# The output projection of blocks 0 to 2 by column halves, between the next block's GLU projections

### What does this kernel compute?

```python
# DMODEL 1024; 8 prompts of 2048 rows, 128 samples of 8 rows; heads 4 x 128; D_FF 2816; CHUNK 64
def _layer(x, p, conf_buf, dn_buf, S, ffn_buf, ...):
    h = _rmsnorm(x, norm_mix_g)
    u = h @ w_in
    c_val, c_gate, qkv, z, b_in, a_in = _split_cols(u)
    conf_out, conf_buf_new = _conformer_conv(c_val, c_gate, conf_buf, ...)   # GLU, causal conv of 31, LayerNorm, swish
    qkv_c, dn_buf_new = _causal_dwconv(qkv, dn_buf, dn_conv_w)               # causal conv of 4
    ...
    o, S_new = _gated_delta_chunked(q, k, v, g, beta, S.astype(jnp.float32))
    o = _rmsnorm(o, dn_norm_g) * jax.nn.silu(z.astype(jnp.float32).reshape(Bn, L, DN_HEADS, DN_HEAD_DIM))
    o = o.reshape(Bn, L, DN_WIDTH).astype(x.dtype)
    x = x + jnp.concatenate([conf_out, o], axis=-1) @ w_out
    up, ffn_buf_new = _causal_dwconv(_rmsnorm(x, norm_ffn_g) @ w_up, ffn_buf, ffn_conv_w, ffn_conv_b)
    gate, val = jnp.split(up, 2, axis=-1)
    x = x + (jax.nn.silu(gate) * val) @ w_down
    x = x + (p @ w_ple) * jax.nn.sigmoid(x @ w_ple_gate)
    return x, conf_buf_new, dn_buf_new, S_new.astype(S.dtype), ffn_buf_new
```

### What was edited?

The output projection of blocks 0, 1 and 2 moves from the end of its block into the next block's projections. It is split by column halves: after GLU units 0 and 1 all tiles get their first 512 columns, after GLU units 2 and 3 the second 512. The last delta transpose of block 0 (`otail`) stands between GLU units 0 and 1. `normf` of tiles 0 and 1 follows the second half of its tile; the transposes (`normb`) of tiles 0 to 3, which stood behind `tail` and the GLU units, now stand behind the q projections 0 to 3, with `normf` of tiles 2 and 3. The weight groups are put in the order of use: wi 0, wo 0, wi 1, wo 1, and then wi 2 to 5. Block 3's own output projection keeps its place and its order of units.

```diff
--- before.py
+++ after.py
@@ -45,11 +45,12 @@
 def weight_groups():
     out = []
     for b in range(len(BLOCKS)):
-        out += [("wi", b, g) for g in (range(6) if b else (2, 3, 4, 5, 0, 1))]
         if b:
+            out += [("wi", b, 0), ("wo", b - 1, 0), ("wi", b, 1), ("wo", b - 1, 1)] + [("wi", b, g) for g in range(2, 6)]
             out += ffn_groups(b - 1)
-        out += [("wo", b, h) for h in range(2)]
-    return out + ffn_groups(LASTB)
+        else:
+            out += [("wi", b, g) for g in (2, 3, 4, 5, 0, 1)]
+    return out + [("wo", LASTB, h) for h in range(2)] + ffn_groups(LASTB)
 
 
 def ffn_groups(b):
@@ -68,14 +69,30 @@
 def projections(b):
 
     yield ("tail", b)
-    for k in range(4 if b else 0):
-        yield ("glu", b, k)
+    after = {}
+    if b:
+        nt = sum(BLOCKS[b - 1])
+        yield ("glu", b, 0)
+        if b == 1:
+            yield ("otail", 0, nt - 1)
+        yield ("glu", b, 1)
+        for t in range(nt):
+            yield ("wout", b - 1, t, 0)
+        for k in (2, 3):
+            yield ("glu", b, k)
+        for t in range(nt):
+            yield ("wout", b - 1, t, 1)
+            if t < 2:
+                yield ("normf", b - 1, t, "ffn")
+        after = {t: [("normb", b - 1, t, "ffn")] + ([("normf", b - 1, t + 2, "ffn")] if t + 2 < nt else []) for t in range(nt)}
     conv = [("cconv", b, k, g) for k in range(4) for g in range(4)] if b else []
     for c in range(16 if b else 12):
         if c < 12:
             yield ("qkv", b, c)
         else:
             yield ("z", b, c - 12)
+        for u in after.get(c, []):
+            yield u
         if 0 < c < 13:
             yield ("qconv", b, c - 1)
         for u in conv[c * 4 // 3:(c + 1) * 4 // 3]:
@@ -209,24 +226,19 @@
     yield ("normb", 0, sum(BLOCKS[0]) - 1, "mix")
     yield ("cols", 2)
     yield ("qh",)
-    left = []
     for b in range(len(BLOCKS)):
         npt, ns = BLOCKS[b]
         nt = npt + ns
         steps = list(delta_steps(b))
         for u in projections(b):
             yield u
-            if left and u[0] in ("tail", "glu"):
-                for v in left.pop(0):
-                    yield v
         if b == LASTP:
             steps += [[("histp", b, kind, g)] for kind in range(2) for g in range((1, 3)[kind])]
         if b == 0:
             dense = beside_first(b)
         else:
             dense = ffn_units(b - 1, norm_units(b + 1) if b < LASTB else [])
-        if b:
-            steps.remove([("otail", b, nt - 1)])
+        steps.remove([("otail", b, nt - 1)])
         total = sum(cols for cols, us in dense)
         put, done, passed = 0, 0, 0
         whole = sum(3 if us[0][0] in ("statesv", "stateso") else 1 for us in steps)
@@ -246,19 +258,15 @@
         if b == 0:
             for t in range(1, nt):
                 yield ("xin", 0, t)
-        for t in range(nt):
-            yield ("wout", b, t)
-            if b == LASTB and t >= 2:
-                yield ("normb", b, t - 2, "ffn")
-            if b == LASTB or t < 2:
-                yield ("normf", b, t, "ffn")
-        if b == LASTB:
-            left = [[("normb", b, t, "ffn")] for t in range(nt - 2, nt)]
-        else:
-            left = [[("normb", b, 0, "ffn"), ("normf", b, 2, "ffn")], [("normb", b, 1, "ffn"), ("normf", b, 3, "ffn")], [("normb", b, 2, "ffn")], [("normb", b, 3, "ffn")]]
-    for us in left:
-        for u in us:
-            yield u
+    nt = sum(BLOCKS[LASTB])
+    for t in range(nt):
+        for h in range(2):
+            yield ("wout", LASTB, t, h)
+        if t >= 2:
+            yield ("normb", LASTB, t - 2, "ffn")
+        yield ("normf", LASTB, t, "ffn")
+    for t in range(nt - 2, nt):
+        yield ("normb", LASTB, t, "ffn")
     for cols, us in ffn_units(LASTB, []):
         for u in us:
             yield u
@@ -945,18 +953,17 @@
                         ins = pe.matmul(os[:, tcols(s4)], lhsT=kdx[g4 // 2][:, (g4 * 4 + s4) % 8, :], rhs=vnew[:, h, :], start=True, stop=True)
                     ins.then_inc(*fills("s", b, t, h, g4))
             elif kind == "wout":
-                t = u[2]
-                if t == 0:
+                t, h = u[2], u[3]
+                if t == 0 and h == 0:
                     pe.wait_ge(*mixed(b))
                 pe.wait_ge(*drained("ot", b, t))
-                for h in range(2):
-                    if t == 0:
-                        weights(("wo", b, h))
-                    o = take("wout", b, t, h)
-                    for kc in range(8):
-                        ins = pe.matmul(o, lhsT=mix(t * 128, t * 128 + 128)[:, kc, :], rhs=wbuf(("wo", b, h))[:, kc, :], start=kc == 0, stop=kc == 7)
-                    ins.then_inc(*fills("wout", b, t, h))
-                    last_of(("wo", b, h), ("wout", b, t, h))
+                if t == 0:
+                    weights(("wo", b, h))
+                o = take("wout", b, t, h)
+                for kc in range(8):
+                    ins = pe.matmul(o, lhsT=mix(t * 128, t * 128 + 128)[:, kc, :], rhs=wbuf(("wo", b, h))[:, kc, :], start=kc == 0, stop=kc == 7)
+                ins.then_inc(*fills("wout", b, t, h))
+                last_of(("wo", b, h), ("wout", b, t, h))
             elif kind == "up":
                 i, q = u[2], u[3]
                 if i == 0 and q == 0:
@@ -1563,12 +1570,11 @@
                 dve.scalar_tensor_tensor(out=mix(t * 128, t * 128 + 128)[:, 4:8, :], in0=bankb("ot", b, t)[:, 0:512].rearrange("p (h i) -> p h i", i=128), scalar=dngT,
                                          in1=sz(t * 128, t * 128 + 128), op0=ALU.mult, op1=ALU.mult).then_inc(*drains("ot", b, t))
             elif kind == "wout":
-                t = u[2]
+                t, h = u[2], u[3]
+                hs = slice(h * 512, (h + 1) * 512)
                 dve.wait_ge(*done("x_in%d" % t, b))
-                for h in range(2):
-                    dve.wait_ge(*filled("wout", b, t, h))
-                    hs = slice(h * 512, (h + 1) * 512)
-                    dve.tensor_tensor(out=xrow(t)[:, hs], in0=xrow(t)[:, hs], in1=bank("wout", b, t, h), op=ALU.add).then_inc(*drains("wout", b, t, h))
+                dve.wait_ge(*filled("wout", b, t, h))
+                dve.tensor_tensor(out=xrow(t)[:, hs], in0=xrow(t)[:, hs], in1=bank("wout", b, t, h), op=ALU.add).then_inc(*drains("wout", b, t, h))
             elif kind == "up":
                 i, q = u[2], u[3]
                 ch = (2 * i, 2 * i + 1, 22 + 2 * i, 23 + 2 * i)[q]
@@ -1814,11 +1820,9 @@
                     pool.wait_ge(*done("on_bf", *((b, t - 1) if t else (b - 1, sum(BLOCKS[b - 1]) - 1))))
                 pw(coef[:, 32:36], coef[:, 36:40], 4).then_inc(*sig("orst", b, t))
             elif kind == "wout":
-                t = u[2]
-                if t == 0:
-                    at_group("wo", b, 0)
-                if t == nt - 1:
-                    at_group("wo", b, 1)
+                t, h = u[2], u[3]
+                if (t == 0) if h == 0 else (t == (nt - 1 if b == LASTB else 0)):
+                    at_group("wo", b, h)
             elif kind == "up":
                 i, q = u[2], u[3]
                 ui = i % 2
```

### What did one profiled run look like?

How to read it: one execution, slowest core, us unless ns; L and a number is a source line. 1 busy time by engine, 2 the same in 40 slices (tenths; PEclk the granted TensorE clock), 3 DMA queues, 4 the chain that set the end, 5 groups by cost and what they waited for, 6 DMA issues and landing times.

```text
span 1711.4 us, 31295 instructions; the slowest of 8 cores (1688.8 to 1711.4 us)
## 1 busy us (share of the span) xinstructions
PE 1433.5 (84%) x9525; PEld 801.6 (47%) x9525; DVE 770.1 (45%) x1383; ACT 597.2 (35%) x1103; POOL 597.6 (35%) x1041
## 2 busy tenths in 40 slices
PE   3877752998989986998989977997898978799995
PEld 2545532444556542444555434554455533355442
DVE  3254555512576634414565454114666515433315
ACT  2542231255434322335444131436444404222204
POOL 2413533274544201663543102543344201343200
PEclk9998976999999988998999988998999989899998
DMA  8332025722544567524444757122343366654361
GB/s 174 65 72 73 8 59 162 151 50 42 92 80 80 129 111 172 99 38 71 89 73 104 156 119 146 30 51 34 73 75 72 57 105 145 133 91 85 69 112 68
DMA packets 39724, 154.54 MB, mean 90 GB/s; under 512 B 4147, under 2 KB 16152, under 8 KB 26719
## 3 DMA queue, kind: packets, MB, share of 16 engines
q0 software_dynamic: 18288, 112.81, 37.1%
q1 hardware_dynamic: 21279, 39.72, 7.4%
HBM read 250.54 MB, written 15.49 MB: 155 GB/s over the span
## 4 chain that ended last, share of the span: by engine, by line
PE 67%; issue 9%; DVE 8%; ACT 6%; DMA 6%; POOL 3%; DVEq 1%; SPq 0%; ACTq 0%; POOLq 0%
PE pb L970 18%; PE pb L1003 8%; PE pb L666 7%; PE pb L746 7%; PE pb L984 6%; DMA xt<-x_p 4%; PE pb L1029 3%; PE pb L651 2%; PE pb L678 2%; PE pb L655 2%; PE pb L841 1%; PE pb L860 1%; POOL small L1653 1%; PE pb L846 1%; PE pb L633 1%
## 5 line engine op out<-in xcount | busy, mean ns | idle before, releaser
L970 PE MATMUL pb<-hTf,wr 128*128 128x512 bf16 x1408 | 341.5, 389 | 4.8 <-DVE rowf L1597 2.3
L970 PEld LDWEIGHTS pb<-hTf,wr 128*128 128x128 bf16 x1408 | 135.2, 100 | 146.3 <-issue 20.6
L1003 PE MATMUL pb<-wr,uniA 128*128 128x512 bf16 x704 | 162.9, 389 | 19.1 <-DVE xt L1615 10.0
L746 PE MATMUL pb<-cbp,dgc 128*128 128x512 bf16 (+2 forms) x620 | 131.1, 350 | 18.8 <-POOL dgc L1766 18.3
L1844 POOL TENSOR_TENSOR dgf<-ident_b,fwT 128x384 bf16<-128x384 bf16 x176 | 142.0, 830 | 0.0
L1766 POOL TENSOR_TENSOR dgc<-ident_b,cwT 128x1024 bf16<-128x1024 bf16 x64 | 118.6, 1862 | 37.5 <-PE pb L748 20.4
L666 PE MATMUL pb<-hTa,wr 128*128 128x512 bf16 x512 | 127.3, 394 | 0.0
L1653 POOL TENSOR_TENSOR small<-small,mhalf 128x1 f32<-128x1 f32 x51 | 28.3, 555 | 276.5 <-DVE small L1329 190.3
L1003 PEld LDWEIGHTS pb<-wr,uniA 128*128 128x128 bf16 x704 | 69.3, 100 | 102.5 <-issue 28.4
L1263 ACT ACTIVATE sig<-pb,colsT 128x512 f32<-128x512 f32 x110 | 68.3, 622 | 93.4 <-PE pb L984 73.2
L984 PE MATMUL pb<-uniC,dgf 128*128 128x512 bf16 (+1 forms) x396 | 95.3, 368 | 0.7
(11 more groups left out here) (356 smaller groups left out, 2615.1 us busy)
## 6 DMA issues: line engine op xcount, KB each, us to landing
wr<-w_up POOLq DMA_DIRECT2D x44, 1024.0 KB, 8.4
wr<-w_in POOLq DMA_DIRECT2D x24, 1024.0 KB, 9.5
wr<-w_down POOLq DMA_DIRECT2D x16, 1024.0 KB, 8.3
xt<-x_p SPq DMA_DIRECT2D x17, 512.0 KB, 8.0
wr<-w_out POOLq DMA_DIRECT2D x8, 1024.0 KB, 8.8
wr<-w_pg POOLq DMA_DIRECT2D x8, 1024.0 KB, 8.6
y_p<-uniC SPq DMA_DIRECT2D x16, 512.0 KB, 2.8
uniC<-x_p SPq DMA_DIRECT2D x13, 512.0 KB, 6.8
```

The costliest lines, as they stand in the source:

```text
L746: ins = insp = pe.matmul(o[:, 0:n], lhsT=dgc[g % 2][:, jj, :], rhs=cbp[:, k, c0 + j:c0 + j + n], start=j == 0, stop=j == CK - 1)
L970: ins = pe.matmul(o[:, 0:c1 - c0], lhsT=wbuf(("wu", b, i))[:, kc, q * 128:(q + 1) * 128], rhs=htf(c0, c1)[:, kc, :], start=kc == 0, stop=k ...
L1003: ins = pe.matmul(bank("down", b, h, t), lhsT=act_rows(t * 128, t * 128 + 128)[:, k0 + kk, :], rhs=wbuf(("wd", b, h, g))[:, kk, :], start= ...
```

### What were the times without the change?

| | before |
|---|---|
| median of 3 executions | 1724.64 us (1722.68 to 1726.02) |
| span of the profiled execution, slowest core | 1711.4 us (cores 1688.8 to 1711.4) |
| PE busy | 1433.5 us, 84% |
| PEld busy | 801.6 us, 47% |
| DVE busy | 770.1 us, 45% |
| ACT busy | 597.2 us, 35% |
| POOL busy | 597.6 us, 35% |
| DMA | 154.54 MB, mean 90 GB/s |
| mean granted TensorE clock | 0.924 (slowest core) |
| chain that ended last | PE 67%, issue 9%, DVE 8%, ACT 6%, DMA 6%, POOL 3%; 4% of it DMA xt<-x_p |

### Did it help?

Slower: a run takes 1.2% more time than it did.

The change made the kernel slower: the ratio of its time to that of the kernel before, run on the same chips, is 1.0116 with a 95% interval of 1.0082 to 1.015. Over 14 executions of each, the medians are 1748.09 us and 1724.84 us; they take in executions in which one die ran slower, which the ratio leaves out. In a later comparison on one chip the ratio was 1.0155 (1.0091 to 1.022). The forecast was a gain, to 1713.5 us. The span of the profiled execution grew from 1711.4 to 1746.8 us.

The account below looks back on a forecast made before the run. TensorE was taken to be starved at block boundaries, waiting for x and VectorE. Gains of 4 us before block 2, 6 before block 3 and 1 before block 1 sum to 11 us: 1713.5 us, likely 1705 to 1724.

Parts of the forecast that it names:

- TensorE is starved, and x is what it waits for: Before block 2 TensorE idles 13.62 us for x; GLU projections fill gaps, worth 4 us there, 6 us before block 3.
- x lands when it did: Before blocks 2 and 3, x reloads land at unchanged times; their chain pieces stood at 18.20 and 18.23 us.
- The strongest way to the other side: x lands 5 us later: At two boundaries, weights fetched beside x reloads delay x 5 us, norm chains starve q projections: 1730 us; slower at 0.11.
- A new idle time of 5 to 10 us after the first q projection: TensorE idles 5 to 10 us behind VectorE's norm chains; block 2's first convolution group at about 697, not 702.48.
- Before block 1, 1 us gained: Before block 1, filling the gap gains 3.5 to 4.5 us, norm chains take back about 2 to 3: 1 us.

### Why was the prediction wrong?

The prediction was a gain of 11 us, to 1713.5 us; measured was a ratio of 1.0116 (1.0082 to 1.015), a loss, and 1.0155 (1.0091 to 1.022) in a second comparison. The main cause is the reload of x: before blocks 2 and 3 its last tile takes 29.6 and 25.6 us from issue to landing where it took 18.3 and 14.8 us (means over the cores), because GpSimd now issues the next weight loads beside it. With the loads for the q and k projections held back until x had landed, and nothing else altered, the ratio was 1.0034 (1.0008 to 1.0061) and the mean span 18.3 us shorter (1705.0 against 1723.3 us). A second cause is what keeps even that kernel from a gain: the way from the first convolution group to the feed-forward part is 7.2, 2.8 and 6.7 us longer in blocks 1, 2 and 3.

- **"TensorE is starved, and x is what it waits for": right.** Of the wait of 13.62 us before block 2 the GLU units did fill a part: from the landing of x to the first convolution group it is 16.0 us where it was 21.4, before block 3 19.4 where it was 26.2. That is 5.4 and 6.8 us; the forecast had some 5.5 us (4 after 1.4 us of norm transposes still to do) and 6 us.
- **"x lands when it did": wrong, and the step that turned the result.** Every row on the reload was taken from a kernel in which GpSimd was held up. It executes its units in order; behind the first weight loads it had to raise a norm value to a power, and that value needs x. For 15.96 us it could issue nothing, and x shared the transfers with two weight loads of 1 MB. The change moved the norm behind the second projection half, so that hold was gone. On the slowest core four loads went out between 3.9 us before and 19.4 us after the last x issue before block 2, the last two of them for the q and k projections, which come only after x. Before block 3 the fourth went out only when x had landed. Cost: 11.3 and 10.8 us, more than the 5.4 and 6.8 us that the filling gained. When the kernel before got two extra copies of a weight group beside x, with no unit moved, x took 37.8 and 36.7 us, and the ratio was 1.0256 (1.0227 to 1.0286). That shows the same mechanism from the other side. How much a load costs depends on when it starts: in the kernel before with one load issued 12 and 8 us sooner, 7.4 to 14.2 us after the last x issue, x was not delayed (16.5 and 15.2 us; ratio 1.0009, 0.9996 to 1.0022). Where the limit lies is open. The Trainium skill, page "DMA: Bandwidth & Descriptors", section "Issuing engines are not separate DMA queues", says that transfers started from the scalar, sync or GpSimd engine run on the same 16 DMA engines and interleave; this case's traces agree, with x going from 18.3 to 37.8 us beside such copies.
- **"The strongest way to the other side: x lands 5 us later": the right mechanism, at half its size.** It was put down to the second GLU group and the second projection half alone. With just these two beside x, and the groups behind them held, the last tile was at 19.4 and 19.3 us, 1.1 and 4.5 us later than before; the groups behind them made the other 10.2 and 6.3 us. The chance of 0.11 was too low for a change that touches when a queue is fed.
- **"A new idle time of 5 to 10 us after the first q projection": right**, 7.84 us on the slowest core. But it was no separate loss: with the norm units moved behind the convolutions the convolution started 3.6 and 4.0 us sooner after x, the stretch behind it became 5.0 and 5.2 us longer, and the ratio was 1.0168 (1.0128 to 1.0208).
- **"Before block 1, 1 us gained": wrong by a second, smaller cause.** The first convolution group of block 1 starts 2.2 us sooner (332.8 us, was 335.0), as forecast, but its way to the feed-forward part is 7.2 us longer; in block 2 it is 2.8 us longer and in block 3 6.7 us. The forecast counted nothing there but 1.4 us of norm transposes before block 2. In block 1 TensorE is busy 5.1 us more (84.5 against 79.4 us) and idle 2.1 us more (9.0 against 6.9 us). Three units of transposes stand in this stretch now, and the mean granted clock is 0.93 and not 0.96: on core 0 it is at half, 1.2 GHz, from 329.6 to 336.4 us, right behind the new idle time, where before it was full. An estimate of what the lower clock costs, the share not granted times the length of the stretch, is 3.4 us (6.6 against 3.2 us). With the change at the first boundary alone, block 3 has the unit order of before and still takes 117.2 us and not 112.3. The one thing that differs in its program is that nearly all results that may take any bank lie two banks further on in PSUM (TensorE's result buffer of eight banks, handed out in turn), the last z projections in the delta rule's banks. So of block 3's 6.7 us some 4.9 are put down to the banks, by elimination; no run moved the banks alone, and a part of it is again a lower clock (0.92 and not 0.93).

The balance, in us of mean span, after (the execution with the clock undisturbed) against before: -2.2 and +7.2 for block 1 (a start of the convolution that is 2.2 us sooner, and the way to the feed-forward part), +11.3 - 5.4 + 2.8 for block 2 (x, from its landing to the convolution, from there to the feed-forward part), +10.8 - 6.8 + 6.7 for block 3, together +24.4 of the measured 25.7. The comparison of two executions on different chips adds an error of its own; the ratios are the firmer figures.

### What carries over to other kernels?

In a program where each engine runs its work in order, an instruction that waits is also a gate for every transfer issued behind it. Before moving such a wait, list which loads it has been holding back and which urgent transfer they will then run beside; where the urgent one is on the critical path, hold the others with a wait of their own. And where buffers or banks are handed out by turn, a moved unit renumbers everything behind it; a stage whose order was not touched got 4.9 us longer here (112.3 to 117.2 us), with nothing else in its program altered.

### What did the hardware show that was not expected?

In one profiled execution of the changed kernel all eight cores showed a granted clock of 0.81 for 127 to 138 us, between the two levels of the other profiles (0.5 and 1.0, 1.2 and 2.4 GHz): eight matmuls of 512 columns took 2.11 us of TensorE's time (722.63 to 724.74 us) and not 1.73, and block 2's way from the convolution to the feed-forward part took 105.6 us and not 90.4. It began while TensorE ran the first GLU units of block 2 and lasted through its projections. None of the other seven profiles has it. The Trainium skill, page "TensorE: Matmul & The Clock Gate", section "Seeing it yourself", describes a current limit that takes a die to 13/16 of the clock when three or more of its cores run dense matmuls. The level agrees (0.8125 in the clock records). The same section of the Trainium skill advises to budget that level for sustained dense matmuls on all cores. These profiles do not bear that out for this kernel, and here the measurement decides: in the seven others the same eight cores ran nearly the same work with records of 1.0 and 0.5 alone. What set it off in the one is not shown.
